# Layer norms by halves of the tokens, and the router's sums joined

### What is the reference?

```
first_block:   h  = rms_norm(x) * (1 + scale1) + shift1;  proj = h @ w_in
               x  = x + gate1 * (concat(mlstm(...), dilated_attention(...)) @ w_out)
               h2 = rms_norm(x) * (1 + scale2) + shift2
               logits = h2 @ w_router + b_router;  affinity = softmax(logits)
               gates, idx = top_k(affinity.T, 64)            # each of 16 experts takes 64 tokens
               hid = silu(h2[idx] @ w_gate) * (h2[idx] @ w_up)
               x  = x + gate2 * scatter_add(idx, (hid @ w_down) * gates)
second_block:  h = layer_norm(concat(meta, x))               # 16 + 512 = 528 tokens
               for l in 0, 1:
                   mix = concat(retention, pool, forgetting_attention)(h @ w_in) @ w_out
                   h = layer_norm(ALPHA * h + mix)           # "norm 0" of the layer
                   y = (silu(h @ w1) * (h @ w3)) @ w2        # width 2816 in between
                   h = layer_norm(ALPHA * h + y)             # "norm 1" of the layer
```

### Which lines change?

Four things change.

1. `row_sums` for chunks 0 to 3 all stand behind the first dense product, none behind the second, chunks 4 and 5 behind the third, 6 and 7 behind the fourth. The routed sum of a chunk goes to another strip than its sum of squares. Token variances get a stage of their own, "tokvar", ahead of "route", so that root and reciprocal wait for that alone.
2. SP issues the first expert's loads in the order 0, 2, 3, 1, 4, 5.
3. Three norms (norm 0 of both layers, norm 1 of layer 0) run by halves of the tokens: strips, token sums, rows, centering, scaling, high and low parts all exist once for each half. The last chunks of the output products ahead of a norm (4 to 7 of w_out, 6 and 7 of w_ffn2, in `SPLIT`) are computed half by half as well, in pairs of chunks.
4. The first two dense tiles (kind "H") are computed by halves, chunk by chunk behind the norm; the third stays "C". SiLU and multiplication of an H tile are done by halves. Layer 1's raw projections run by halves too, with the second half's strips, token sums and rows put among the first half's products. The 14 products of line 2750 become 8 ahead of a dense stage, and go ahead of layer 1.

```diff
-            for j in range(6):
-                if j == 1:
+            for j in (0, 2, 3, 1, 4, 5):
+                if j == 2:
                     sp.wait_ge(ym_done, MH)
...
-        KINDS = ('CCCSSCSSCSS', 'SSCSSCSSCSS')
+        SPLIT = (4, 6)
+        KINDS = ('HHCSSCSSCSS', 'SSCSSCSSCSS')
...
+            def half_root(plan, k, h, t):
+                act.wait_ge(a_freed, plan.count(f"tok{k}{h}"))
+                act.activation(tokst[:, 4, 3 * h:3 * h + t], tokst[:, 3, 3 * h:3 * h + t], ACT.Sqrt, bias=eps2[:, 0:1], scale=1.0).then_inc(tok_std, 1)
+            def half_row(plan, k, h, part, stage, hw):
+                b = plan.take(act, apair, a_filled, f"{stage}{k}{h}", 0)
+                act.activation(part[:, hw * h:hw * h + hw], b[:, 0, 0:hw], ACT.Copy).then_inc(a_freed, 1)
+            def half_high(n, h, chunks, bias, rows, hw):
+                for c in chunks:
+                    act.wait_ge(scaled, chunks_before(n, h) + c + 1)
+                    act.activation(h_hi[:, c, hw * h:hw * h + hw].bitcast(FR), rows[:, c, hw * h:hw * h + hw], ACT.Identity, bias=bias[:, c:c + 1], scale=1.0).then_inc(normed, 1)
...
+                half_high(n0, 0, (2, 3), shift0, X, hw)
+                half_root(ALl, 0, 1, tiles)
+                half_high(n0, 0, (4,), shift0, X, hw)
+                half_row(ALl, 0, 1, mu, "mean", hw)
+                half_row(ALl, 0, 1, rstd, "rstd", hw)
+                half_high(n0, 0, (5, 6, 7), shift0, X, hw)
+                half_high(n0, 1, (0, 1, 2), shift0, X, hw)
+                weights_high(l, TILE_U[0][2])
+                half_high(n0, 1, (3, 4, 5, 6, 7), shift0, X, hw)
...
+            def half_center(n, h, c, hw):
+                dve.tensor_tensor(X[:, c, hw * h:hw * h + hw], X[:, c, hw * h:hw * h + hw], mu[:, hw * h:hw * h + hw], ALU.add).then_inc(centered, 1)
+            def half_open(plan, k, n, h, gain, rows, hw):
+                dve.wait_ge(a_freed, plan.count(f"mean{k}{h}"))
+                for c in range(4):
+                    half_center(n, h, c, hw)
+                dve.wait_ge(a_freed, plan.count(f"rstd{k}{h}"))
+                half_scale(n, h, 0, gain, rows, hw)
+            def half_chunk(n, h, c, gain, bias, rows, hw):
+                if c + 1 < KC:
+                    half_scale(n, h, c + 1, gain, rows, hw)
+                dve.wait_ge(normed, chunks_before(n, h) + c + 1)
+                dve.scalar_tensor_tensor(h_lo[:, c, hw * h:hw * h + hw].bitcast(FR), rows[:, c, hw * h:hw * h + hw], bias[:, c:c + 1], h_hi[:, c, hw * h:hw * h + hw],
+                                         ALU.add, ALU.subtract).then_inc(h_low, 1)
+                if c + 4 < KC:
+                    half_center(n, h, c + 4, hw)
...
+                half_output(0)
+                dve.wait_ge(w_low, LU * l + OP_U + 4)
+                weights_low(l, TILE_U[0][0])
+                half_output(1)
+                half_output(2)
+                half_tokens(ALl, 0, n0, 0, tiles)
+                half_output(3)
+                weights_low(l, TILE_U[0][1])
+                half_open(ALl, 0, n0, 0, gain0, X, hw)
+                for c in range(KC):
+                    half_chunk(n0, 0, c, gain0, shift0, X, hw)
+                    if c == 3:
+                        half_tokens(ALl, 0, n0, 1, tiles)
+                half_open(ALl, 0, n0, 1, gain0, X, hw)
+                for c in range(KC):
+                    half_chunk(n0, 1, c, gain0, shift0, X, hw)
...
-                for b, w, x in ((squared, ones[:, 0:32], sq2), (routed, wroutg[:, c, :], x2)):
-                    last = pe.matmul(b[q:q + 32, :], w, x[:, c, :], start=c < 4, stop=c >= 4)
+                for b, at, w, x in ((squared, q, ones[:, 0:32], sq2), (routed, (q + 64) % P, wroutg[:, c, :], x2)):
+                    last = pe.matmul(b[at:at + 32, :], w, x[:, c, :], start=c < 4, stop=c >= 4)
...
                 dense(vclaim("mix", m), out1, (y_hi, f_lo), m, v_filled)
-                row_sums(m)
-            for c in range(4, KC):
-                row_sums(c)
+                for c in ((0, 1, 2, 3), (), (4, 5), (6, 7))[m]:
+                    row_sums(c)
...
+                for c in range(KC + 2):
+                    if c < KC:
+                        half_tile(0, 0, c)
+                    if c >= 2:
+                        half_tile(1, 0, c - 2)
+                    if c == 1:
+                        half_tokens(ALl, 0, n0, 1, hw)
+                    elif c == 4:
+                        half_row(ALl, 0, n0, 1, 0, hw)
+                        half_row(ALl, 0, n0, 1, 1, hw)
+                for t in range(2):
+                    for c in range(KC):
+                        half_tile(t, 1, c)
```

More of the change, by code:

```diff
@@ L553, in program @@
                 UNITS += [[("w_ffn1_2", P * i, P, 0), ("w_ffn3_2", P * i, P, 0)]]
-                USED += [("tile", (g, s), 2 if kind == "C" else 4)]
+                USED += [("tile", (g, s), 3 if kind == "H" and s == 0 else 4 if kind == "S" else 2)]
                 if kind == "S":
@@ L559, in program @@
             UNITS += [[("w_ffn2_2", P * m, P, HALF_F * P * g)] for m in range(KC)]
-            USED += [(VL, f"dn{g}", m) for m in range(KC)]
+            USED += [(VL, f"dn{g}", KC - 1 if g == 1 and m >= SPLIT[1] else m) for m in range(KC)]
         LU = len(UNITS)
@@ L1185, in _ @@
                 weights_high(l, 3)
-                for j in range(4):
-                    b, freed = (take("rawq", j), a_freed) if j < 2 else (VLl.take(act, vpair, v_filled, "rawk", j - 2), v_freed)
-                    act.activation(halves(raw[j // 2][:, j % 2, :]), b[:, :, 0:HW], ACT.Copy).then_inc(freed, 1)
+                for h in range(2):
+                    for i in range(2):
+                        b, freed = (take("raw1", i), a_freed) if h == 1 else (VLl.take(act, vpair, v_filled, "raw0", i), v_freed)
+                        act.activation(raw[i][:, :, HW * h:HW * h + HW], b[:, :, 0:HW], ACT.Copy).then_inc(freed, 1)
                 weights_high(l, 4)
@@ L2114, in _ @@
                         break
-                    for m in range(KC):
+                    for m in range(KC if g == 0 else SPLIT[1]):
                         if g == 0:
@@ L3064, in _, with half_product @@
-                last_moments(ALl, 0, banks, X, xsq, norm_index(l, 0), lambda c: pe.wait_ge(v_freed, VLl.count("op", c)), end)
+                hw, n0, n1 = S // 2 if end else HW, norm_index(l, 0), norm_index(l, 1)
+                def half_product(b, j, w, col, hi, lo, h, chunks, opened, final):
+                    for c in chunks:
+                        for i, (w_, x) in enumerate(terms(w, hi, lo)):
+                            last = pe.matmul(b[:, j, 0:hw], w_[:, c, col:col + P], x[:, c, hw * h:hw * h + hw].bitcast(FR),
+                                             start=c == opened and i == 0, stop=c == final and i == 2)
+                    return last
@@ L3071, in _, with half_tile @@
-                side_by_side(outputs, h_hi, h_lo, lambda c: pe.wait_ge(h_low, KC * norm_index(l, 0) + c + 1), end)
+                half_bank = ((vpair[FIRST_V[l]], vpair[1 - FIRST_V[l]]), (apair[0], apair[1]))
+                def half_tile(t, h, c):
+                    if c == 0:
+                        if h == 0:
+                            pe.wait_ge(v_freed, VLl.count("op", KC - 2 + t))
+                        else:
+                            pe.wait_ge(a_freed, ALl.count("rstd01"))
+                    pe.wait_ge(h_low, chunks_before(n0, h) + c + 1)
+                    w = weights(TILE_U[0][t])
+                    for j in range(2):
+                        last = half_product(half_bank[h][t], j, w, P * j, h_hi, h_lo, h, (c,), 0, KC - 1)
+                    if c == KC - 1:
+                        last.then_inc(tile_filled, 1)
```

300 lines of the change are left out of this document (239 added, 61 removed).

### What does the profiler show before the change?

How to read it: one execution, slowest core, us unless ns; L and a number is a source line. 1 busy time by engine, 2 the same in 40 slices (tenths; PEclk the granted TensorE clock), 3 DMA queues, 4 the chain that set the end, 5 groups by cost and what they waited for, 6 DMA issues and landing times.

```text
span 2641.3 us, 38134 instructions
## 1 busy us (share of the span) xinstructions
PE 2541.8 (96%) x16065; PEld 1838.2 (70%) x16065; DVE 1177.4 (45%) x1946; ACT 730.3 (28%) x1253; POOL 249.1 (9%) x253
## 2 busy tenths in 40 slices
PE   7989899999999999999999999999999999999998
PEld 4756664444444444444479978999999997798897
DVE  5667641111111121111254366856744446784874
ACT  3326530000000010000043254433433225442441
POOL 2426110000000000000000530000000062000000
PEclk9999899999999999999999999999999999999999
DMA  8372049999999999999942102332342220233432
GB/s 292 110 270 91 2 149 404 423 428 429 429 429 429 428 429 429 429 429 428 428 108 66 57 17 68 105 93 81 100 133 73 66 72 1 80 99 102 112 111 73
DMA packets 241357, 561.19 MB, mean 212 GB/s; under 512 B 29801, under 2 KB 194035, under 8 KB 216140
## 3 DMA queue, kind: packets, MB, share of 16 engines
q1 hardware_dynamic: 236240, 548.48, 54.0%
q0 software_dynamic: 2080, 8.37, 0.9%
q10 hardware_dynamic: 2908, 2.47, 0.3%
HBM read 555.07 MB, written 4.23 MB: 212 GB/s over the span
## 4 chain that ended last, share of the span: by engine, by line
PE 78%; DMA 9%; DVE 4%; ACT 2%; issue 1%; SPq 0%; DVEq 0%; POOL 0%; ACTq 0%
PE vpsum L2784 15%; PE vpsum L2537 10%; DMA ring<-w_down 9%; PE vpsum L2570 9%; PE apsum L2784 6%; PE apsum L2723 6%; PE vpsum L2723 5%; PE apsum L2521 4%; PE apsum L2793 3%; PE vpsum L2620 1%; PE apsum L3017 1%; PE vpsum L3105 1%; PE apsum L2620 1%; PE apsum L2886 1%; PE apsum L2810 1%
## 5 line engine op out<-in xcount | busy, mean ns | idle before, releaser
L2537 PE MATMUL vpsum<-ring,arena 128*64 128x512 f32 x2048 | 443.4, 593 | 0.0
L2537 PEld LDWEIGHTS vpsum<-ring,arena 128*64 128x64 f32 x2048 | 145.5, 137 | 287.8 <-issue 287.5
L2784 PE MATMUL vpsum<-work_r,wring_r 128*128 128x264 f32 (+1 forms) x1758 | 272.9, 316 | 0.0
L2570 PE MATMUL vpsum<-ring,arena 128*64 128x512 f32 x1024 | 241.6, 627 | 24.3 <-DMA ring<-w_down 24.3
L2784 PEld LDWEIGHTS vpsum<-work_r,wring_r 128*128 128x128 f32 x1758 | 247.1, 188 | 25.4 <-issue 3.3
L1771 DVE TENSOR_TENSOR arena<-arena,vpsum 128x512 f32<-128x512 f32 x32 | 20.6, 684 | 407.4 <-PE vpsum L2537 407.4
L2570 PEld LDWEIGHTS vpsum<-ring,arena 128*64 128x64 f32 x1024 | 80.2, 144 | 160.0 <-issue 157.6
L1764 DVE TENSOR_TENSOR wring_r<-wring,wring_r 128x1408 fp32r<-128x1408 f32 (+3 forms) x72 | 142.7, 1991 | 85.6 <-ACT wring_r L1110 85.6
L2784 PE MATMUL apsum<-stream_r,wring_r 128*128 128x264 f32 (+1 forms) x1272 | 178.6, 299 | 0.8 <-DVE shared L2068 0.7
L2784 PEld LDWEIGHTS apsum<-stream_r,wring_r 128*128 128x128 f32 x1272 | 166.3, 188 | 11.8 <-issue 4.4
L2723 PE MATMUL apsum<-work_r,wring_r 128*128 128x264 f32 (+1 forms) x1344 | 170.7, 283 | 0.0
(11 more groups left out here) (501 smaller groups left out, 3681.5 us busy)
## 6 DMA issues: line engine op xcount, KB each, us to landing
ring<-w_gate SPq DMA_DIRECT2D x64, 2048.0 KB, 20.1
ring<-w_up SPq DMA_DIRECT2D x64, 2048.0 KB, 14.4
ring<-w_down SPq DMA_DIRECT2D x64, 2048.0 KB, 17.7
wring<-w_ffn SPq DMA_DIRECT2D x88, 512.0 KB, 4.6
ring<-w_ada SPq DMA_DIRECT2D x12, 2048.0 KB, 13.8
wring<-w_ffn SPq DMA_DIRECT2D x32, 704.0 KB, 4.6
ring<-w_in SPq DMA_DIRECT2D x5, 2048.0 KB, 18.8
wring<-w_in SPq DMA_DIRECT2D x8, 1024.0 KB, 5.6
```

The costliest lines, as they stand in the source:

```text
L2537: last = pe.matmul(banks[g][CAP * blk:CAP * blk + CAP, :], xin[:, 2 * r + c, :], w[:, at:at + 512], start=r + c == 0, stop=r + c == 4)
L2570: last = pe.matmul(Y_BANK[half][CAP * blk:CAP * blk + CAP, :], hidT[:, g, j, CAP * blk:CAP * blk + CAP], w[blk][:, D * j + 512 * half:D * ...
L2784: last = pe.matmul(dst, w_[:, c, col:col + P], x_.bitcast(FR), start=c == opened and i == 0, stop=c == chunks - 1 and i == 2)
```

### How long did it take before?

| | |
|---|---|
| median of 3 runs | 2642.57 us (2641.73 to 2643.63) |
| profiled execution | 2643.11 us, span 2641.3 us |
| PE busy | 2541.8 us, 96% |
| DVE busy | 1177.4 us, 45% |
| ACT busy | 730.3 us, 28% |
| POOL busy | 249.1 us, 9% |
| first block, to the first expert product | about 404 us |
| experts | about 404 to 1334 us |
| second block, layer 0 | about 1334 to 2031 us |
| second block, layer 1 | about 2031 to 2641 us |

### What was expected?

PE, busy 96% of the span, was taken to bound the kernel, with loads binding the experts. Terms −3.9 + 5.3 + 5.6 − 0.6 + 3.4 = +9.8 gave 2652.9 us profiled, 2652.4 as a median, range 2648 to 2657.

### Did it help?

About level: a run takes 0.45% more time than it did.

The changed kernel takes 2654.94 us (median of 7 runs, 2649.26 to 2663.90), the kernel before 2642.57 in the same session: a ratio of 1.0045, with an interval of 1.0026 to 1.0065. It is slower, by about 12 us. The profiled execution took 2652.26 us, with a span of 2650.5, 9.2 more than before.

The account below looks back on a forecast made before the run.

Parts of the forecast that it names:

- Router: Router's sums between and behind the four dense products: logits first used at 376.4, −3.9 us (bounds −2.9 and −4.5).
- The bound of −2.9: The router's smallest gain: −2.9 us, with a pair of chunks' sums at 1.84 us, no overlap.
- First loads: Start of the experts' weight loads on SP's queue: the new order wins 0 us (bounds −1 and 0).
- DVE's price of halves: Layer 0's first norm on DVE: 48 half instructions cost 19.0 us, 2.7 more than before.
- Opening: Layer 0's first norm opens on DVE at 1613.85, 3.1 us earlier than before.
- Stall: Layer 0's first norm: DVE waits 3.4 us for chunk 5's high part, behind ACT's row copies (bounds 0 and 4.5).
- Norm's end: Layer 0's first norm ends on DVE at 1639.2, against 1633.24 before.
- List from there to the given weights: DVE's work from the end of layer 0's first norm to the given weights: 26.15 us, against 24.8 before.
- Tile: First seven-product tile on PE starts later: +5.3 us in layer 0, +5.6 us in layer 1.
- Clock: Two new PE stands of 8 us, each ahead of gapless PE work, lose 1.7 each: +3.4 us (bounds 0 and 6.8).
- the forecast without a fall of the clock: Whole kernel without the 3.4 us of clock loss behind PE's stands: 2649.0 us.
- Norm 1: Layer 0's second norm, ahead of the raw projections: −0.6 us (bounds −2.5 and +3).

Follow-up runs that it names:

- e1: The kernel before with only the router's sums and the load order of the change; ratio 0.9988 to the kernel before, median 2642.60 us.
- e2: The changed kernel with half 1's rows issued two pieces sooner on PE and copied by ACT behind all high parts of half 0; ratio 1.0014 to before.
- e6: The changed kernel with the first seven-product tile's weight sums (4 DVE instructions) moved into DVE's wait for ACT; 2651.43 us, ratio 1.0019 to before.
- e4: The changed kernel with a second plain tile ahead of the first seven-product tile, its weights cut in DVE's wait; 2636.55 us, ratio 0.9974 to before.
- e3: The changed kernel with 28 unread products on PE ahead of each layer's first seven-product tile; ratio 1.0032 to the kernel before.
- e5: The changed kernel once more, without an edit, with its own profile; ratio 1.0043 to the kernel before.
- e8: The changed kernel, tile order kept, with weight sums in DVE's wait and half 1's rows sooner in all three norms; 2643.9 us, ratio 0.9999 to before.
- e7: The changed kernel with two plain tiles ahead of the first seven-product tile and half 1's rows sooner in all three norms; 2628.25 us, ratio 0.9939 to before.

### Why was the prediction right?

It said 2652.4 and slower; 2654.94 came. Its steps, one by one:

- **Router**: −3.9 forecast, −3.73 measured, in seven of the nine profiles with it (−2.8 in two). The tail is 2.0 (371.55 to 373.51) and not 2.6, but it starts 0.9 later behind the first dense product than reckoned, for PE first waits 0.77 for ACT's copy of the sums. The bound of −2.9 counts a pair at 1.84 once; a pair stands in the sum twice, which makes it −2.0. With the first block's 3.14 added, the logits are used at 376.65 and the first held load leaves at 404.0, where 376.4 and 404 were forecast.
- **First loads**: 0 forecast; e1, which holds the router's edit too, shows no stage that gained or lost by it.
- **DVE's price of halves**: 19.0 us forecast for 48 half instructions. From 1604.70 to the end of the last low part, 1629.95, less the waits (3.73 + 0.49 + four of 0.18) and the second half's statistics (1.28), it is 19.0. So 2.7 more than the 16.3 of full ones. The fixed latency of the Trainium skill's page "VectorE: DVE Perf Modes" ("The TRN2 errata — SBUF-src ops pay a fixed extra latency per instruction") is borne out in kind: 2.7 lies between 1.45 and 3.75, the estimates by its two figures.
- **Opening**: 3.1 sooner forecast, 2.98 measured against the end of the attention. **Stall** for chunk 5's high part: 3.4 forecast, 3.73 (3.06 in layer 1). e2 took it away and got 3.8 and 3.1 back.
- **Norm's end**: 6.0 later forecast, 6.0 measured. **List from there to the given weights**: 26.15 forecast; 1629.95 to 1656.35 is 26.4. **Tile**: +5.3 and +5.6 forecast, +5.7 and +6.2 measured. e6 shortened the list by 2.8 and the tile came 2.65 sooner; e4 took the tile out of the list's way and the loss was gone.
- **Clock**: 1.7 forecast for each stand, 2.45 and 2.66 measured, the term that was mis-sized. The price was taken from a window in which only part lay at the lower level; behind a stand of 8 the whole of 5.5 us was granted 0.51. e3 shows that it is the stand: with PE kept busy 0.1 is left. That also takes away the forecast without a fall of the clock (2649.0). The Trainium skill's page "TensorE: Matmul & The Clock Gate" ("Why this matters for your kernels") warns of such gaps, and the trace agrees: 0.51 granted behind a stand of 7.95.
- **Norm 1**: −0.6 forecast, −0.1 measured. It had a stall of its own, 3.96 on DVE, where I had counted 3.4.

The forecast's sum was +9.8, the spans differ by 9.2. The agreement is closer than the method: two things that it doesn't hold, the first block (−3.1) and the experts and attention 0 (−2.4), are met by attention 1 (+2.4) and by the two tiles and the two losses of clock, each 0.4 to 1.0 dearer than forecast and 2.7 together. That these cancel is luck: the first block alone came out between −3.3 and +4.9 in the nine profiles. The runs' median lies 12 above before, and e5 again 11.

### What carries over to other kernels?

Before work is cut in halves so that an engine may start sooner, follow the engine that does the cutting to its next deadline: here DVE had 2.1 and 1.6 us to spare in front of the seven-product tile, and the change made it later by 7.6 there in layer 0 (6.0 at the norm's end, 1.6 behind it). Then look whether work that needs little of that engine can be put in front of the deadline: one more plain tile there, with its weights cut in a wait of DVE, turned 12 us lost into 7 won, and into 16 with the rows sooner. In an in-order list, a copy that waits for a slow engine delays everything queued behind it; put it behind what is ready.

### What did the runs show of the hardware that I had not expected?

A stand of PE of 4.05 us cost nearly as much clock as one of 7.95: the 24 products behind took 5.55 and 5.76 us and not 3.25. In e2 stands of 6.74 and 8.02 cost less (4.86 and 4.78 for the 24), and so did the 5.34 of e8's layer 1 (4.61), so the loss doesn't grow with the stand in this range; what decides is open. The router shows the same on a smaller scale: in e4 and e6 its last eight products took 1.87 and in the changed kernel 1.04, with half the clock granted, though PE's waits ahead of them (0.52 and 0.77) are the same in all three. That is the 0.9 that these two routers lack. In e4, the window (columns as above) and the products:

```profile
379.40:381.10 1.70, 1.70 (x9) 1.70 (x10) 0.18 (x1) 1.50 (x2) 1.70 (x4) 0.50 1.00 424
```
```profile
379.40 1.87 PE L2668 MATMUL vpsum<-shared,arena 128*128 128x16 f32 x8
```

The attention stages have two lengths that differ by about 2.3 us, though nothing in them was changed. The difference lies in single DVE instructions that take some 0.3 to 0.8 longer at some times and not at others, while POOL works beside them; here the same multiplication by a column, once in the kernel before and once after, with POOL at work beside both:

```profile
1527.15 1.52 DVE L1984 TENSOR_SCALAR body<-body,ast 128x528 f32<-128x528 f32 x1
```
```profile
1519.66 0.85 DVE L2121 TENSOR_SCALAR body<-body,ast 128x528 f32<-128x528 f32 x1
```

Layer 0's was short in the two profiles of the changed kernel alone; layer 1's was long in those two and in e6, e7 and e8, on the chip of e5. It is not shown that POOL's work is the cause, nor what sets which length comes; no kernel tried it, and the chip is not excluded for layer 1. For a comparison of profiles it means that the stages are to be compared one by one, since the first block alone came out between 3.3 shorter and 4.9 longer than before.
